# Matmuls of constants while TensorE waits, in a two-model forward pass on one core

### What does this kernel compute?

```python
aff = jax.nn.softmax(logits, axis=-1)
g, idx = lax.top_k(aff.transpose(2, 0, 1), cap)          # 64 rows for each of 16 experts
...
out = out * g[..., None].astype(out.dtype)
return jnp.zeros_like(h).at[bi, idx].add(out)            # combine
...
def layer_norm(x, g, b):
    xf = x.astype(jnp.float32)
    mu = jnp.mean(xf, axis=-1, keepdims=True)
    var = jnp.mean(jnp.square(xf - mu), axis=-1, keepdims=True)
    return ((xf - mu) * lax.rsqrt(var + LN_EPS) * g.astype(jnp.float32) + b.astype(jnp.float32)).astype(x.dtype)
...
score = jnp.where(causal[None], score, -jnp.inf)
_, idx = lax.top_k(score, topk)                          # sparse attention, 64 of 256
```

### What was edited?

A helper issues a number of matmuls of the identity matrix with 256 columns of constants into a PSUM bank that is free at that time. Nobody reads what they write. It is called in routing, in the combine, in every norm (ahead of the first transposes only behind a feed-forward), behind the first gated embedding step, and around the top 64 of the sparse attention.

```diff
+def keep_busy(k, pe, bank, count):
+
+    for _ in range(count):
+        pe.matmul(k.ps[:, bank, 0:256], k.ident, k.arena[:, 0:256], start=True, stop=True)

 routing, tensor:
         last.then_inc(aff_turned, 1)
+        keep_busy(k, pe, 7, 5)
         pe.wait_ge(slots_ready, 1)
...
         last.then_inc(slots_turned, 1)
+        keep_busy(k, pe, 7, 1)

 experts_combine, tensor:
                 weighted_sum(k, pe, [NG - 1], t, half, 2 * t + half).then_inc(sum_done, 1)
+        keep_busy(k, pe, 7, 7)
         turn.tensor(pe)

 NormAndTurn:
+        self.ahead, self.spare = ahead, (7, 0)
...
     def tensor(self, pe):
         k = self.k
+        keep_busy(k, pe, self.spare[0], self.ahead)
         for t in range(ST):
+            if t:
+                keep_busy(k, pe, self.spare[0], 3)
             for half in range(2):
...
                 last.then_inc(self.turned, 1)
+        keep_busy(k, pe, self.spare[1], 3)

 ffn:
-    norm = NormAndTurn(k, sums_done, 2 * ST * u, 0.5)
+    norm = NormAndTurn(k, sums_done, 2 * ST * u, 0.5, ahead=4)

 ple, tensor:
         pe.drain().then_inc(k.slot_freed, 4)
+        if out is None:
+            keep_busy(k, pe, 4, 3)

 sparse_attention, tensor:
         scores(1)
+        keep_busy(k, pe, 3, 6)
         pe.wait_ge(q["vector_put"], 2)
         turn_pair(3)
         pe.wait_ge(q["turned_put"], INDEX_TURNS + 3)
         turn_pair(4)
+        keep_busy(k, pe, 3, 1)
```

More of the change, by code:

```diff
@@ L1411, with __init__ @@
 class NormAndTurn:
-    def __init__(self, k, sums_done, sums_before, factor):
+    def __init__(self, k, sums_done, sums_before, factor, ahead=0):
         sem = k.sem
         self.k, self.sums_done, self.sums_before, self.factor = k, sums_done, sums_before, factor
+        self.ahead, self.spare = ahead, (7, 0)
         self.u = k.norms
```

### What does the profiler show before the change?

One profiled execution on the slowest core, in us unless ns is written; L12 is line 12 of the kernel. 1 busy time (PEld: TensorE's weight loads), 2 busy tenths in 40 slices (PEclk: granted clock), 3 DMA queues, 4 the chain that ended last, 5 costly groups with the idle time before them and its releaser, 6 DMA issues.

```text
span 2649.1 us, 33525 instructions
## 1 busy us (share of the span) xinstructions
PE 2177.1 (82%) x13608; PEld 1313.8 (50%) x13608; DVE 894.8 (34%) x1510; ACT 676.3 (26%) x1188; POOL 247.3 (9%) x236
## 2 busy tenths in 40 slices
PE   7997666777666767766767699999999999899998
PEld 6763222221222212222212388775887788776886
DVE  5453000000000000000000288584665666565664
ACT  3432000000000000000000155412555555544544
POOL 2110000000000000000000098051000000040000
PEclk8998666655666556566567799999999999899999
DMA  5148999999999999999999935521654354233540
GB/s 207 48 159 352 425 424 426 426 426 425 425 425 425 425 426 425 425 425 425 426 425 426 395 143 191 190 88 71 263 190 179 142 186 173 111 135 120 190 178 17
DMA packets 80438, 754.01 MB, mean 285 GB/s; under 512 B 9864, under 2 KB 10025, under 8 KB 16937
## 3 DMA queue, kind: packets, MB, share of 16 engines
q1 hardware_dynamic: 78920, 750.21, 69.3%
q10 hardware_dynamic: 1440, 2.75, 0.3%
HBM read 751.88 MB, written 1.05 MB: 284 GB/s over the span
## 4 chain that ended last, share of the span: by engine, by line
PE 49%; DMA 41%; DVE 5%; SPq 3%; issue 1%; ACT 1%; DVEq 0%; POOL 0%; PEldq 0%; POOLq 0%; ACTq 0%; PEld 0%
DMA ring<-in_w_gate 35%; PE ps L1548 12%; PE ps L1561 9%; PE ps L1550 6%; DMA ring<-in_w_down 4%; PE ps L1246 3%; SPq L1207 2%; PE ps L428 2%; PE ps L1843 2%; PE ps L2055 2%; PE ps L2214 1%; DMA ring<-in_w_up 1%; PE ps L1493 1%; PE ps L1870 1%; PE ps L957 1%; PE ps L977 1%
## 5 line engine op out<-in xcount | busy, mean ns | idle before, releaser
L1246 PE MATMUL ps<-ring,arena 128*32 128x352 f32 x3072 | 464.9, 754 | 169.2 <-DMA ring<-in_w_gate 89.6
L1548 PE MATMUL ps<-hsplit,w 128*128 128x512 f32 x1408 | 500.4, 398 | 0.0
L1550 PE MATMUL ps<-hsplit,w 128*128 128x256 f32 x1408 | 394.9, 280 | 0.0
L1246 PEld LDWEIGHTS ps<-ring,arena 128*32 128x32 f32 x3072 | 110.9, 152 | 513.4 <-DMA ring<-in_w_gate 185.6
L1289 ACT ACTIVATE arena<-ps 128x352 f32<-128x352 f32 x32 | 13.1, 461 | 1140.8 <-PE ps L1246 1140.8
L1548 PEld LDWEIGHTS ps<-hsplit,w 128*128 128x128 f32 x1408 | 264.5, 188 | 64.4
L1301 DVE TENSOR_TENSOR arena<-arena,ps 128x352 f32<-128x352 f32 x32 | 15.3, 518 | 803.3 <-ACT arena L1289 803.3
L1550 PEld LDWEIGHTS ps<-hsplit,w 128*128 128x128 f32 x1408 | 265.8, 189 | 3.1
L1561 PE MATMUL ps<-w,hidsplit 128*128 128x512 f32 x1056 | 255.4, 391 | 0.0
L1626 DVE TENSOR_TENSOR w<-ring,w 128x1024 fp32r<-128x1024 f32 x176 | 227.8, 1298 | 28.3 <-ACT w L1584 28.2
L1561 PEld LDWEIGHTS ps<-w,hidsplit 128*128 128x128 f32 x1056 | 192.1, 188 | 40.8
(11 more groups left out here) (409 smaller groups left out, 2475.2 us busy)
## 6 DMA issues: line engine op xcount, KB each, us to landing
ring<-in_w_gate SPq DMA_DIRECT2D x96, 1408.0 KB, 35.0
ring<-in_w_up SPq DMA_DIRECT2D x96, 1408.0 KB, 35.1
ring<-in_ffn_w SPq DMA_DIRECT2D x88, 1536.0 KB, 6.6
work<-in_w_down SPq DMA_DIRECT2D x64, 1536.0 KB, 36.5
ring<-in_w_down SPq DMA_DIRECT2D x32, 1536.0 KB, 35.5
work<-in_w_up SPq DMA_DIRECT2D x32, 1408.0 KB, 33.2
work<-in_w_gate SPq DMA_DIRECT2D x32, 1408.0 KB, 34.5
ring<-in_w_down SPq DMA_DIRECT2D x32, 1024.0 KB, 34.2
```

The lines of the kernel that those rows point to most:

```text
L1246: last = pe.matmul(k.ps[32 * g:32 * g + CAP, 2 * w + half, 0:FH], k.xin[:, kk, 0:CAP] if first_one else xe[:, kk, :], slot(k, base + n)[:, ...
L1548: pe.matmul(k.ps[:, bank(c, w), :], k.w13[:, b, w, 0, kk, :], k.hsplit[:, :, kk, :], start=(kk == 0), stop=False, skip_group_check=True)
L1550: last = pe.matmul(k.ps[:, bank(c, w), 0:S], k.w13[:, b, w, 1, kk, :], k.hsplit[:, 0, kk, :], start=False, stop=(kk == DK - 1), skip_group ...
```

### What were the times without the change?

| what | value |
|---|---|
| time, median of 3 runs | 2649.97 us (2649.24 to 2652.69) |
| time of the profiled execution | 2650.84 us |
| span of the profile | 2649.1 us |
| TensorE matmul busy | 2177.1 us (82%) |
| VectorE busy | 894.8 us (34%) |
| ScalarE busy | 676.3 us (26%) |
| mean granted TensorE clock | 0.8 |
| the chain that ended last | TensorE 49%, DMA 41%, VectorE 5% |

### What was expected?

The prediction took the kernel to be bound, around the change, by chains between engines. Gains of 9 us in norms and 2 us in combine and gate stage, less 1 us, made about 10 us: 2640 us, range 2629 to 2649.

### Did it help?

The edit saved 0.65% of the run time.

The changed kernel took 2634.53 us (median of 5 runs, 2632.77 to 2640.09) against 2652.69 us for the kernel before on the same chip (median of 5 runs). The ratio is 0.9935, 95% interval 0.9922 to 0.9948: it is faster by 0.65%, which is 17 us (the two medians lie 18 us apart). The execution behind the profile of after took 2633.42 us and has a span of 2631.6 us. Its TensorE matmul busy time rose from 2177.1 to 2195.3 us while the time fell by 17 us.

The account below looks back on a forecast made before the run.

Parts of the forecast that it names:

- The clock falls in the waits and costs time behind them: In a norm the granted clock goes from 1.00 to 0.79 and 0.50, slowing late transposes and the next stage's matmuls.
- A norm gives back 1.5 us, 9 us for six: If the clock stays up, each of six norms wins 1.5 us from transposes and the next stage's first matmuls.
- That cut: Per norm, 2.3 us was counted as 1.5, since some stage starts wait for splits by VectorE instead.
- Combine and embedding step give 2 us: Combine and the gate stage, outside the norms, may give 2 us more.
- Nothing from routing and the top 64: Five short matmuls fill little of routing's 12 us; no gain counted there or for the top 64.
- One microsecond off, since some gaps stay too empty to hold the clock: Some gaps stay too empty to hold the clock, which takes 1 us off the gain.
- An added matmul costs 0.22 us, so four take 0.9 us and three 0.65: In norms, 256-column matmuls cost about 0.22 us each at full clock, fit their gaps and cost nothing by themselves.
- a slack of 1.4 us: In a norm, four added matmuls take about 0.9 us of the 2.28 us gap before the transposes.
- The way to a slower end: Clock falls anyway; half-rate added matmuls outlast gaps, delaying transposes and stage starts about 0.4 us each: 2653 us; slower chance 0.06.
- The sum: Norms 9 us, combine and gate stage 2 us, less 1 us for gaps too empty: about 10 us won.

### Why was the prediction right, and where it was off?

The kernel became faster by 17 us (2634.53 us against 2652.69 us, ratio 0.9935), because the matmuls that nobody reads keep TensorE's granted clock at 1.00 in nearly all the waits of the second model and in the combine, and the real matmuls behind each wait then run at full rate. The number that shows it is that of the same kernel with the added matmuls cut from 256 to 16 columns, all else alike: 2653.67 us, 1.0009 of the kernel before, with the clock at 0.50 behind the last norm again. The prediction was 2640 us with a range of 2629 to 2649. Its mechanism held; the price of an added matmul was wrong, and most of its terms were too low. Where a gain by place is given, it is read from the start times of the same matmuls in the traces of before and after.

- **The clock falls in the waits and costs time behind them.** Right. Before the change the last norm had TensorE busy for 1.72 and 2.64 us of two stretches of 4 us, and the clock went from 1.00 to 0.79 and 0.50; after it the engine was busy for 3.7 to 3.9 us of four and the clock stayed at 1.00. The two levels are the 1.2 and 2.4 GHz of which the Trainium skill tells ("TensorE: Matmul & The Clock Gate", section "What's actually happening": throttled is the default state, and activity releases it). The trace agrees, as the busy times just given show. In the kernel with 16 columns the added instructions were all there, and they did not hold the clock.
- **A norm gives back 1.5 us, 9 us for six.** Too low: it was 2.0 us, 11.8 us for six. The prediction took the last norm's price from its rows, 0.6 us of transposes and 1.7 us of matmuls behind them, 2.3 us, and then cut it to 1.5, since some stage starts would wait for VectorE's splits. That cut was the error for four of the six: the last one gave 2.1 us, and those into the conv and S5 stage, the second feed-forward and the embedding step 2.2, 2.8 and 2.7. The largest had not been read at all: the feed-forward begins with residual matmuls that are gated by no split and went from 6.75 to 3.81 us behind the conv and S5 norm. The cut fits the norm ahead of the sparse attention (0.9): that stage waits for a split by VectorE, 5.65 us before and still 4.35 us after, and the clock fell there all the same (0.65 from 2272 to 2277 us). The fourth feed-forward gained only 1.2 us for another reason: the clock had been low there for a shorter time, and the same residual matmuls had taken 5.44 us and not 6.75. With the matmuls in the norms alone, a kernel of 2639.22 us, the six came out nearly the same, 11.6 us in sum.
- **Combine and embedding step give 2 us.** Too low by half: 2.7 and 1.65 us, 4.4 together. In the combine the 16 transposes alone went from 3.68 to 1.97 us, and behind them stand the same residual matmuls. With all the added matmuls except those of the norms the kernel took 2647.03 us, 4 us less than before.
- **Nothing from routing and the top 64.** Nearly right: 0.3 and 0.5 us. In routing VectorE's wait is too long for five matmuls, and the mean clock from 218 to 230 us only went from 0.54 to 0.67. At the top 64 the transposes and the score matmuls behind them were up to 1.7 us further ahead, but TensorE then waits for other engines again, and most of it was given back.
- **One microsecond off, since some gaps stay too empty to hold the clock.** Right in kind: from 2100 to 2350 us the mean clock is 0.98 and not 1.00, with low stretches behind the fourth norm and around the top 64. What they cost was not measured.
- **An added matmul costs 0.22 us, so four take 0.9 us and three 0.65.** Wrong, and by a factor of two. The step read one record of the profile as one matmul; a float32 matmul is two. Four took 1.99 us and three 1.46, so a norm behind a feed-forward got 4.9 us of added work where the prediction counted about 2. They still fitted, with 0.18 us to spare in the gap ahead of the transposes and none to be seen between them, so it cost nothing; but that was luck, as the prediction believed in a slack of 1.4 us that was not there. Whether half of this work would have held the clock was not tested. With the number doubled the kernel took 2653.06 us, the clock as high as ever: the overrun ate all 17 us. The way to a slower end that the prediction named, added matmuls that outlast their gap, is thus real; it came with twice the count and not with a low clock.
- **The sum.** 9 + 2 - 1 = 10 us against 11.8 (norms) + 4.4 (combine, embedding step) + 1.0 (top 64 and inside the conv and S5 stage) = 17.2 us by start times. The terms were too low, not wrong in kind. The forecast of 2640 us looks closer than this because it starts from 2649.97 us, and the kernel before took 2652.69 us when it ran beside the changed one.

What stays open: why two places (the conv and S5 stage, 0.43 us, and the embedding step, 1.4 us with the norms' matmuls alone) gained without any matmul added in them. What is shown is the clock: in the kernel before it was 0.57 from 2086 to 2090 us, at the start of the third feed-forward, and it was 1.00 at the same matmuls (2078 to 2082 us) with the norms' matmuls alone. In the conv and S5 stage TensorE was busy for 12.33 us of 15 with the full change and for 12.47 us without the norms' matmuls, and the clock was 1.00 and 0.89, though the same matmuls and the same wait stood ahead of the fall. So one and the same stage can keep the clock in one run and lose it in another; that the time at which it comes decides this is not shown.

### What carries over to other kernels?

Where TensorE waits for other engines for a few microseconds between dense stretches, look at the granted clock behind the wait and at the pace of the next matmuls; if they come at half rate, work in the gap can buy it back, and its worth is at most half of the time that the low-clock work behind the wait takes (3.68 us became 1.97, 6.75 became 3.81), read stage by stage. Size the filling by its measured length: fill the gap and no more, as every added matmul beyond it delays the real work by its full length. A busy share tells nothing here: matmul busy time rose by 18 us while the time fell by 17, and the Trainium skill ("Trainium Kernel Development and Optimization", section "Performance Expectations") calls matmul busy time a bad measure of how close a kernel is to its roofline and the weight loads' busy share a good one. Here the weight loads' busy time rose too (1313.8 us before, 1323.7 after) without any more useful work, so with added matmuls it does not serve either.

### What did the runs show of the hardware?

- The clock fell to 0.50 in a norm whose longest wait of TensorE was 2.28 us, with real transposes between the waits (2.28, 1.35 and 1.54 us).
- The number of added matmuls did not decide it: with 150 records of 16 columns the clock in the second model was as without any, with 150 records of 256 columns (379 ns median each, two to a matmul) it was held nearly throughout.
- The same matmuls with the same wait of 2.4 us kept the clock at 1.00 in one run and lost it (0.59 in the next 4 us) in another, where they came at another time; why is not shown.
- A matmul of float32 shows as two records (75 added matmuls, 150 records), a transpose as one. The pace of 0.24 us by record is 0.49 us by matmul of 256 columns at full clock, and 0.89 us in routing (4.47 us for five) at the low one.
